# One step or two for an inverse square root: Ln and Exp on ScalarE against Sqrt on ScalarE and a reciprocal on VectorE

## The chip, the cores and the metric

The kernel runs on one NeuronCore of a Trainium2 chip. The metric is the device time of one execution in microseconds (us). The core has a matrix engine (TensorE, PE in the profile, with its weight loads as PEld), three engines for elementwise work (VectorE, DVE; ScalarE, ACT; GpSimd, POOL), a queue engine for transfers (SyncE, SP), and on-chip memory: SBUF, and 8 PSUM banks of 128x512 fp32 that only TensorE fills by products.

## The reference, cut to what matters

Four blocks stand one behind the other on a sequence of 512 tokens with 1024 features, all in fp32: two blocks of the same form (`l` = 0, 1), one "even" and one "odd" block. The first two are

```
hn = rms_norm(h, attn_norm[l]);  proj = hn @ w_in[l]
y_a = rwkv7_mixer(proj part)       # kk = kk * rsqrt(max(sum(kk*kk), 1e-24)); group norm with rsqrt(var + eps)
y_b = retention_mixer(proj part)   # y * rsqrt(mean(y*y) + eps) per head
y_c = mla_mixer(proj part)         # rms_norm of two latents, then softmax attention
h = h + concat(y_a, y_b, y_c) @ w_out[l]
hn = rms_norm(h, ffn_norm[l]);  h = h + (silu(gate) * up) @ w_down[l]
```

The even block is a gated convolution and a recurrence (sigmoid, tanh, exp, sqrt) with a norm before and after, the odd block a gated linear attention (GLA) of four heads with a norm per head, and again a norm before and after. So the kernel takes 29 inverse square roots of whole 128x512 tiles: per layer one of `attn`, one each of the latents (`mqs`, `mkvs`), two `kks` (the length of the removal key), two `rss` (retention), two `yvar` (group norm), one of `ffn`; then `even`, `final`, `even_post`, `odd`, four `gss` (one per GLA head) and `odd_post`.

## The kernel before, in words

Features lie on the 128 partitions, tokens along the free dimension, so an activation is 8 tiles of 128x512. Each weight matrix is streamed as slabs of up to 128x2048 into a ring of two slots. A slab is split into two parts before use: ScalarE copies it rounded into `ring_high` (line 1235), VectorE subtracts to get `ring_low` (line 1696), and TensorE makes three products per tile from the parts (lines 582 to 584). `prepare(name)` on both engines makes the parts of a slab and of the next one; the parts have two slots as well, so the high part of a slab waits until TensorE is through with the one two before it. Activations are split in the same way (`high`, `low`, `gained_low`: lines 1241, 1703, 1708).

Every engine runs one program in the order in which it is written, with waits on semaphores between them: there is no scheduler. A product takes the next of 8 banks (`group`), and waits for the release of the bank's last user. A norm is not applied ahead of the product: the squares are summed over the partitions by a product with ones (`norm_sum`), ScalarE turns the sum into `rstd`, and VectorE multiplies the results of the products by it (`scaled`, line 1671; `scale_bank`, line 1677).

The inverse root is `exp(-0.5 * ln(x))`: two passes of ScalarE (`inverse_root`, lines 1210 and 1212), and three for `kks` (`inverse_length`, lines 1218 to 1222, where Relu and a tiny bias keep the argument positive). Whoever uses it waits for the count of the last pass (`taken(key)`). Ln and Exp are in one table set of ScalarE, and the kernel asks for that set by hand ahead of time in places where it has left it:

```
act.preload_act_table_set(ROOTS)
```

It stands ahead of the `attn` root, ahead of the attention scores, behind the `vgate` sigmoids of layer 1, ahead of `even`, behind the even block, and behind the gates `gr` of the odd block. All other table loads are put in by the compiler, directly at the instruction that needs them, so behind that instruction's waits.

VectorE's order around the roots matters. In `retention`/`rwkv` of a layer it runs: the scores of heads 0 and 1 times the decay (line 1993), `removal_key()` (line 1953, needs `kks`), scores of heads 2 and 3 with `keys()` within them (lines 1960 to 1965), `decayed()` (lines 1971 to 1981), the `rss` gating (lines 2003, 2005), the bonus (line 2010), the low parts of two slabs (line 1696), then the masks of the triangular inverse (lines 2023 to 2029), on which TensorE's first `T1` product (line 822) waits. In the odd block it runs `gla_states(hd)` (from line 2298), `gla_cum`, `gla_decayed(hd)` (to line 2283), `gla_gated(hd)` (lines 2333, 2337; needs `gss`) for the heads in turn; ScalarE runs `gla_logs` (Exp, Ln, lines 1563, 1565), `gla_exps` (Exp, lines 1573 to 1575), `gla_out` and the root in turn.

Of the kernel before, what the change touches and what calls it, by code (L numbers as in the profile page):

```python
# [23 lines left out]
ACT = mybir.ActivationFunctionType  # L24
# [5 lines left out]
P = 128  # L30
# [32 lines left out]
TINY = 1e-24  # L63
ROOTS = "natural_log_exp_and_others"
# [283 lines left out]
def two_blocks(nc, x_in, pos_in, slabs_in, par_in, small_in, gates_in, con_in, out):  # L348
    with ExitStack() as ctx:
# [33 lines left out]
        epsilon = sb("epsilon", [P, 5])  # L383
# [813 lines left out]
        def _(act):  # L1197
# [16 lines left out]
            def inverse_length(key, to):  # L1214

                act.wait_ge(psum_ready, finished(key))
                b = bank(key)
                f(to, b[:, :], ACT.Relu, bias=epsilon[:, 4:5]).then_inc(cnt.up(act_done), 1)
                act.wait_ge(cnt.sem, cnt.value)
                f(to, to, ACT.Ln, bias=epsilon[:, 2:3]).then_inc(cnt.up(act_done), 1)  # L1220
                act.wait_ge(cnt.sem, cnt.value)
                f(to, to, ACT.Exp, scale=-0.5).then_inc(cnt.up(act_released), 1)
# [32 lines left out]
            act.wait_ge(epsilon_ready, cnt.next(epsilon_ready, 5))  # L1255

            for l in range(DEPTH):
# [18 lines left out]
                act.preload_act_table_set(ROOTS)  # L1276
                inverse_root(("ss", ("attn", l)), rstd[:, :], D)
# [12 lines left out]
                inverse_root(("mqs", l), A(51)[:, 0, :], Q_RANK)  # L1290
                inverse_root(("mkvs", l), A(52)[:, 0, :], KV_RANK)
# [51 lines left out]
                act.preload_act_table_set(ROOTS)  # L1343
# [28 lines left out]
                for hp in range(2):  # L1372
                    inverse_length(("kks", l, hp), A(31 + hp)[:, 0, :])
                for m in range(4):
                    copy_out(("ot", l, m), A(4 + m)[:, 0, :])
                if l:
# [4 lines left out]
                    act.preload_act_table_set(ROOTS)  # L1381
# [9 lines left out]
                for hp in range(2):  # L1391
                    inverse_root(("rss", l, hp), A(hp)[:, 0, :], 64)
# [43 lines left out]
                for hp in range(2):  # L1436
                    inverse_root(("yvar", l, hp), A(51 + hp)[:, 0, :], RW_HD, 1)
# [13 lines left out]
                inverse_root(("ss", ("ffn", l)), rstd[:, :], D)  # L1451
# [35 lines left out]
            act.preload_act_table_set(ROOTS)  # L1487
            inverse_root(("ss", "even"), rstd[:, :], D, 3)
            inverse_root(("ss", "final"), A(28)[:, 0, :], D)
# [40 lines left out]
            act.preload_act_table_set(ROOTS)  # L1530

            def outputs(name, tag, slab_of, base):
# [11 lines left out]
                inverse_root(("ss", tag), A(52)[:, 0, :], D)  # L1544
# [8 lines left out]
            inverse_root(("ss", "odd"), rstd[:, :], D)  # L1553
# [44 lines left out]
            act.preload_act_table_set(ROOTS)  # L1598
# [16 lines left out]
            def gla_inverse_root(hd):  # L1615
                inverse_root(("gss", hd), A(GLA_DEV)[:, 0, :], GLA_DV)
# [13 lines left out]
            gla_inverse_root(0)  # L1630
# [4 lines left out]
            gla_inverse_root(1)  # L1635
            gla_highs(0)
            gla_out(2)
            gla_inverse_root(2)
# [4 lines left out]
            gla_inverse_root(3)  # L1643
# [5 lines left out]
        def _(dve):  # L1649
# [4 lines left out]
            def sum_squares(before=None):  # L1654
                acc = A(51)[:, 0, :]
                for m in range(DT):
# [8 lines left out]
                    else:  # L1665
                        cp(acc, sq).then_inc(cnt.up(sig), 1)

# [42 lines left out]

            for n, eps in enumerate((EPS, RW_GN_EPS, TINY, EPS * EPS, -TINY)):
                dve.memset(epsilon[:, n:n + 1], eps).then_inc(cnt.up(epsilon_ready), 1)
# [78 lines left out]
            for l in range(DEPTH):  # L1791
# [37 lines left out]
                dve.wait_ge(*taken(("ss", ("attn", l))))  # L1829
# [44 lines left out]
                dve.wait_ge(*taken(("mqs", l)))  # L1874
# [3 lines left out]
                dve.wait_ge(*taken(("mkvs", l)))  # L1878
# [635 lines left out]
```

## Time and profile before

| | |
|---|---|
| time of three runs | 2212.07, 2213.51, 2215.99 us (median 2213.51) |
| the profiled execution | 2215.99 us, its span 2214.2 us |
| mean granted TensorE clock | 0.968 |
| busy: TensorE products | 2056.8 us, 93% of the span |
| busy: VectorE / ScalarE / GpSimd | 1157.4 us (52%) / 804.8 us (36%) / 89.9 us (4%) |
| transfers | 75 GB/s on average |
| chain of work that ended last | TensorE 79%, VectorE 11%, ScalarE 7% |
| table loads on ScalarE | 53, 1.283 us each |

The span runs from the first to the last instruction. A busy share is a mean over stages with different limits. A releaser ("<-DVE ring_low L1696") is what ended an engine's idle time.

### The profile page before, as it was taken

How to read it: one execution, taken by the hardware profiler on the slowest of the kernel's cores; microseconds unless marked ns; L12 is line 12 of the kernel's file. 1: busy time of each engine (PE TensorE's matmuls, PEld its weight loads, DVE VectorE, ACT ScalarE, POOL GpSimd, SP SyncE). 2: the span in 40 equal slices, each digit the busy share in tenths (PEclk: the TensorE clock that was granted, in tenths of full speed). 3: DMA queues.
4: the chain of work that ended last, by engine and by line, in shares of the span. 5: the costliest groups of instructions: out<-in, count | busy, mean ns of one | idle time of the engine just before them, and what ended most of it. 6: DMA issues, size and time to landing. Idle time of an engine off the chain costs nothing.

```text
span 2214.2 us, 29462 instructions
## 1 busy us (share of the span) xinstructions
PE 2056.8 (93%) x12698; PEld 1665.6 (75%) x12698; DVE 1157.4 (52%) x1547; ACT 804.8 (36%) x1086; POOL 89.9 (4%) x61
## 2 busy tenths in 40 slices
PE   6998789999999999878799999999999979799886
PEld 5786587888888887648688888887777768588665
DVE  7355645543444535555454334467666642553853
ACT  3245523322223324552332222244545442333232
POOL 4010110000000001012000000000000000200000
PEclk9999999999999999988999999999999989899988
DMA  5220001222322322001022232233222222132010
GB/s 200 105 79 1 31 12 57 95 83 98 114 90 79 110 104 74 6 1 41 21 95 95 85 115 95 73 122 120 76 96 76 95 76 84 41 114 77 1 39 38
DMA packets 25472, 166.81 MB, mean 75 GB/s; under 512 B 2816, under 2 KB 3072, under 8 KB 9472
## 3 DMA queue, kind: packets, MB, share of 16 engines
q1 hardware_dynamic: 25344, 164.93, 21.5%
q8 instruction: 101, 1.65, 0.3%
q14 instruction: 27, 0.22, 0.0%
HBM read 162.82 MB, written 2.10 MB: 74 GB/s over the span
## 4 chain that ended last, share of the span: by engine, by line
PE 79%; DVE 11%; ACT 7%; issue 3%; DMA 0%; POOL 0%; DVEq 0%; SPq 0%; ACTq 0%; POOLq 0%
PE bank L582 22%; PE bank L584 22%; PE bank L583 21%; PE bank L608 4%; PE bank L822 3%; DVE ring_low L1696 2%; PE bank L729 2%; ACT ring_high L1235 1%; PE bank L716 1%; DVE arena L2174 1%; ACT arena L1498 1%; PE bank L1156 1%; PE bank L836 1%; PE bank L791 1%; ACT arena L1353 0%
## 5 line engine op out<-in xcount | busy, mean ns | idle before, releaser
L582 PE MATMUL bank<-arena_split,ring_high 128*128 128x512 f32 x2252 | 892.8, 396 | 57.8 <-DVE ring_low L1696 40.8
L583 PE MATMUL bank<-arena_split,ring_high 128*128 128x512 f32 x2252 | 882.2, 392 | 0.0
L584 PE MATMUL bank<-arena_split,ring_low 128*128 128x512 f32 x2252 | 881.8, 392 | 0.0
L582 PEld LDWEIGHTS bank<-arena_split,ring_high 128*128 128x128 f32 x2252 | 426.4, 189 | 161.9 <-DVE ring_low L1696 35.2
L583 PEld LDWEIGHTS bank<-arena_split,ring_high 128*128 128x128 f32 x2252 | 426.5, 189 | 92.2 <-issue 4.3
L584 PEld LDWEIGHTS bank<-arena_split,ring_low 128*128 128x128 f32 x2252 | 426.1, 189 | 89.6
L1696 DVE TENSOR_TENSOR ring_low<-ring,ring_high 128x2048 fp32r<-128x2048 f32 (+3 forms) x161 | 344.3, 2140 | 160.3 <-ACT ring_high L1235 159.5
L1235 ACT ACTIVATE ring_high<-ring 128x2048 fp32r<-128x2048 f32 (+3 forms) x161 | 284.3, 1768 | 385.6 <-PE bank L584 383.1
L1253 ACT ACTIVATE arena<-bank 128x512 f32<-128x512 f32 x72 | 43.1, 599 | 259.6 <-DVE bank L1677 259.5
L1204 ACT ACTIVATE arena<-bank 128x512 f32<-128x512 f32 (+3 forms) x113 | 58.4, 532 | 182.7 <-PE bank L584 98.0
L1677 DVE TENSOR_TENSOR bank<-bank,rstd 128x512 f32<-128x512 f32 x72 | 50.2, 697 | 89.9 <-PE bank L584 89.9
L2121 DVE TENSOR_TENSOR arena<-arena,bank 128x512 f32<-128x512 f32 x44 | 30.3, 688 | 119.4 <-PE bank L584 117.8
L608 PE MATMUL bank<-arena 128*128 128x512 f32 (+8 forms) x256 | 89.8, 509 | 1.4 <-ACT arena L1380 1.3
L1703 DVE TENSOR_TENSOR arena_split<-arena,arena_split 128x512 fp32r<-128x512 f32 x94 | 61.5, 688 | 53.1 <-ACT arena_split L1241 53.0
L608 PE MATMUL bank<-arena,con 128*128 128x512 f32 (+1 forms) x122 | 63.5, 648 | 10.3 <-DVE arena L1664 4.3
L1671 DVE TENSOR_TENSOR arena<-bank,rstd 128x512 f32<-128x512 f32 (+1 forms) x43 | 29.6, 689 | 61.0 <-PE bank L584 60.8
L582 PE MATMUL bank<-ring_high,arena_split 128*128 128x256 f32 (+1 forms) x208 | 61.4, 295 | 0.0
L584 PE MATMUL bank<-ring_high,arena_split 128*128 128x256 f32 (+1 forms) x208 | 60.6, 291 | 0.0
L583 PE MATMUL bank<-ring_low,arena_split 128*128 128x256 f32 (+1 forms) x208 | 60.5, 291 | 0.0
L822 PEld LDWEIGHTS bank<-arena 64*64 64x64 f32 x1792 | 56.3, 141 | 5.2 <-issue 5.1
L822 PE MATMUL bank<-arena 64*64 64x64 f32 x1792 | 57.0, 225 | 2.7 <-issue 2.6
L1737 DVE TENSOR_TENSOR h<-h,bank 128x512 f32<-128x512 f32 x32 | 22.0, 687 | 71.0 <-PE bank L584 70.9
(288 smaller groups left out, 1833.0 us busy)
## 6 DMA issues: line engine op xcount, KB each, us to landing
ring<-slabs_in SPq DMA_DIRECT2D x122, 1024.0 KB, 4.9
ring<-slabs_in SPq DMA_DIRECT2D x32, 704.0 KB, 4.1
con<-con_in SPq DMA_DIRECT2D x1, 2176.0 KB, 10.1
h<-x_in SPq DMA_DIRECT2D x4, 512.0 KB, 8.4
out<-h SPq DMA_DIRECT2D x4, 512.0 KB, 2.6
ring<-slabs_in SPq DMA_DIRECT2D x3, 512.0 KB, 3.5
ring<-slabs_in SPq DMA_DIRECT2D x2, 768.0 KB, 4.7
arena<-gates_in SPq DMA_DIRECT2D x1, 1536.0 KB, 8.8
```

Of the source, the lines that this page charges most:

```text
L582: pe.matmul(out, weight[0], right[0], start=start, stop=False)
L583: pe.matmul(out, weight[0], right[1], start=False, stop=False)
L584: return pe.matmul(out, weight[1], right[0], start=False, stop=stop)
L608: mm = pe.matmul(b[out_rows, 0:N], w, r, start=(k == 0), stop=(k == len(weights) - 1))
L729: mm = pe.matmul(b[:, i * 64:(i + 1) * 64], p[:, j * P:(j + 1) * P], A(39 + j)[:, 0, hd * 64:(hd + 1) * 64], start=(i == 0 and j == 0), st ...
L822: mm = pe.matmul(bk[rows_of(s), block(hp, j)], A(left)[at], A(right)[at], start=(hp == 0 and j == 0), stop=(hp == 1 and j == NT - 1))
L1204: f(dst, b[rows, 0:n], func, scale=scale).then_inc(cnt.up(act_released), 1)
L1235: f(ring_high[:, n % SLOTS, 0:cols], ring[:, at % SLOTS, 0:cols], ACT.Copy).then_inc(cnt.up(slab_high_ready), 1)
L1253: f(dst, bank(key)[:, :], ACT.Silu).then_inc(cnt.up(act_released), 1)
L1677: tt(b[:, :], b[:, :], rstd[:, :], MUL).then_inc(cnt.up(scaled_ready), 1)
L1696: tt(ring_low[:, n % SLOTS, 0:cols], ring[:, at, 0:cols], ring_high[:, n % SLOTS, 0:cols].bitcast(F32), SUB).then_inc(cnt.up(slab_split), 1)
L1703: tt(R(dst), src, R(high).bitcast(F32), SUB).then_inc(cnt.up(parts_ready), 1)
```

## The change

Each root becomes Sqrt on ScalarE (`deviation`) and a reciprocal on VectorE in the same tile (`invert`, `invert_norm`), placed where VectorE waited for the root before. `inverse_length` goes the same way, with a maximum on VectorE between the two. All six requests for the table set are removed.

```diff
-            def inverse_root(key, to, n, eps=0):
+            def deviation(key, to, n, eps=0):
 
                 act.wait_ge(psum_ready, finished(key))
                 b = bank(key)
-                f(to, b[:, :], ACT.Ln, bias=epsilon[:, eps:eps + 1], scale=1.0 / n).then_inc(cnt.up(act_done), 1)
-                act.wait_ge(cnt.sem, cnt.value)
-                f(to, to, ACT.Exp, scale=-0.5).then_inc(cnt.up(act_released), 1)
...
+                f(to, b[:, :], ACT.Sqrt, bias=epsilon[:, eps:eps + 1],
+                  scale=1.0 / n).then_inc(cnt.up(act_released), 1)
...
-                act.preload_act_table_set(ROOTS)
-                inverse_root(("ss", ("attn", l)), rstd[:, :], D)
+                deviation(("ss", ("attn", l)), rstd[:, :], D)
...
                 for hp in range(2):
-                    inverse_length(("kks", l, hp), A(31 + hp)[:, 0, :])
+                    deviation(("kks", l, hp), A(31 + hp)[:, 0, :], 1, 2)
...
+            def invert(key, t):
+
+                dve.wait_ge(*taken(key))
+                dve.reciprocal(A(t)[:, 0, :], A(t)[:, 0, :]).then_inc(cnt.up(dve_done), 1)
+                dve.wait_ge(cnt.sem, cnt.value)
+
+            def invert_norm(tag):
+
+                dve.wait_ge(*taken(("ss", tag)))
+                dve.reciprocal(rstd[:, :], rstd[:, :]).then_inc(cnt.up(dve_done), 1)
+                dve.wait_ge(cnt.sem, cnt.value)
...
-                dve.wait_ge(*taken(("ss", ("attn", l))))
+                invert_norm(("attn", l))
...
                     for hp in range(2):
                         dve.wait_ge(*taken(("kks", l, hp)))
+                        ts(A(31 + hp)[:, 0, :], A(31 + hp)[:, 0, :], 1e-12, None, MAX).then_inc(cnt.up(dve_done), 1)
+                    dve.wait_ge(cnt.sem, cnt.value)
+                    for hp in range(2):
+                        invert(("kks", l, hp), 31 + hp)
                         stt(A(31 + hp)[:, 0, :], k_(hp), pr(f"k_k{l}", hp), A(31 + hp)[:, 0, :], MUL, MUL).then_inc(cnt.up(dve_done), 1)
...
                 for hp in range(2):
-                    dve.wait_ge(*taken(("rss", l, hp)))
+                    invert(("rss", l, hp), hp)
...
             def gla_gated(hd):
 
-                dve.wait_ge(*taken(("gss", hd)))
+                invert(("gss", hd), GLA_DEV)
```

The other roots are edited in the same way: `mqs`, `mkvs`, `yvar`, `ffn`, `even`, `final`, `even_post`, `odd`, `odd_post`. The constant tile `epsilon` loses one column.

## Rows read from the trace of the kernel before

**Rows 1.** Groups of VectorE by shape: count | busy us, mean ns | idle before.
```profile
L1935 DVE RECIPROCAL stat<-stat 128x4 f32<-128x4 f32 x16 | 2.7, 168 | 0.0
L1769 DVE RECIPROCAL splus<-splus 128x16 f32<-128x16 f32 x1 | 0.3, 252 | 0.0
...
L1779 DVE TENSOR_TENSOR splus<-splus,stat 128x16 f32<-128x16 f32 x7 | 1.2, 175 | 0.2
...
L1671 DVE TENSOR_TENSOR arena<-bank,rstd 128x512 f32<-128x512 f32 x40 | 27.6, 689 | 59.8 <-PE bank L584 59.7
L1843 DVE TENSOR_SCALAR arena<-arena,omu 128x512 f32<-128x512 f32 x14 | 6.8, 488 | 0.5
```

**Rows 2.** Groups of ScalarE by shape: the two passes of a root.
```profile
L1210 ACT ACTIVATE arena<-bank,epsilon 128x512 f32<-128x512 f32 x19 | 13.0, 683 | 34.8 <-PE bank L608 34.6
L1212 ACT ACTIVATE arena<-arena 128x512 f32<-128x512 f32 x19 | 12.0, 631 | 0.6
```

**Rows 3.** Timeline of ScalarE: start us, duration us; a table load in the even block.
```profile
1520.18 1.28 ACT L1511 ACT_TABLE_LOAD   x1
1521.47 0.63 ACT L1511 ACTIVATE arena<-arena 128x512 f32<-128x512 f32 x1
```

**Rows 4.** Timeline of VectorE and TensorE behind the first norm; idle time in brackets.
```profile
52.16 2.28 DVE L1696 TENSOR_TENSOR ring_low<-ring,ring_high 128x2048 fp32r<-128x2048 f32 x1
...
55.19 0.39 PE L582 MATMUL bank<-arena_split,ring_high 128*128 128x512 f32 x1
```

**Rows 5.** Timeline of VectorE behind `yvar` and `ffn` of layer 0.
```profile
355.47 0.69 DVE L1737 TENSOR_TENSOR h<-h,bank 128x512 f32<-128x512 f32 x1 [10.82 <-PE bank L584]
...
398.59 0.70 DVE L1677 TENSOR_TENSOR bank<-bank,rstd 128x512 f32<-128x512 f32 x1 [5.61 <-PE bank L584]
```

**Rows 6.** Timeline of TensorE at the first attention scores of layer 0.
```profile
180.37 0.48 PE L716 MATMUL bank<-con,arena 128*128 128x128 f32 x1 [3.01 <-ACT arena L1353]
```

**Rows 7.** Stretches: from:to, length, busy us of each engine, PEclk, DMA share, GB/s.
```profile
core 0: us, PE busy (x) PEld busy (x) DVE busy (x) ACT busy (x) POOL busy (x), PEclk, DMA share, GB/s
247.20:265.10 17.90, 10.14 (x51) 4.58 (x48) 17.62 (x26) 8.29 (x10) 4.26 (x2) 0.99 0.00 1
265.10:278.80 13.70, 11.12 (x258) 9.61 (x260) 13.60 (x17) 6.63 (x12) 3.57 (x2) 0.87 0.39 154
...
1894.20:1898.20 4.00, 3.93 (x9) 3.14 (x10) 4.00 (x5) 1.78 (x4) 1.88 (x3) 0.50 0.06 25
```

**Rows 8.** Timeline of layer 1: removal key, GpSimd beside it, last mask, first `T1`.
```profile
975.35 4.82 DVE L1953 SCALAR_TENSOR_TENSOR arena<-arena,par 128x512 f32<-128x512 f32 x2
...
974.52 2.35 POOL L2410 TENSOR_TENSOR arena<-arena 128x1024 f32<-128x1024 f32 x1 [94.68 <-ACT arena L1380]
...
1009.87 0.68 DVE L2029 TENSOR_TENSOR arena<-arena,con 128x512 f32<-128x512 f32 x1
...
1012.10 0.37 PE L822 MATMUL bank<-arena 64*64 64x64 f32 x2
```

**Rows 9.** Timeline of VectorE and TensorE at the entry of the even block.
```profile
1494.64 5.39 DVE L2147 SCALAR_TENSOR_TENSOR h<-h,par,arena 128x512 f32<-128x512 f32 x8 [0.55 <-ACT arena L1212]
...
1501.95 2.33 DVE L2190 SCALAR_TENSOR_TENSOR arena<-arena,par 128x512 f32<-128x512 f32 x3
...
1509.05 0.59 PE L608 MATMUL bank<-arena 128*128 128x512 f32 x1
```

**Rows 10.** Timeline of TensorE behind `even_post` and behind `odd`.
```profile
1894.27 0.77 PE L582 MATMUL bank<-arena_split,ring_high 128*128 128x512 f32 x1 [6.22 <-DVE arena_split L1708]
...
1925.33 0.80 PE L582 MATMUL bank<-arena_split,ring_high 128*128 128x512 f32 x1 [5.62 <-DVE ring_low L1696]
```

**Rows 11.** Timeline of the GLA heads and of the last norm, all engines.
```profile
2091.95 0.80 PE L1136 MATMUL bank<-arena 64*128 64x256 f32 x2 [4.03 <-DVE arena L2298]
...
2114.42 0.69 ACT L1210 ACTIVATE arena<-bank,epsilon 128x512 f32<-128x512 f32 x1 [1.07 <-PE bank L608]
...
2120.68 0.80 PE L1136 MATMUL bank<-arena 64*128 64x256 f32 x2 [5.24 <-DVE arena L2298]
...
2139.54 0.75 DVE L2333 SCALAR_TENSOR_TENSOR arena<-arena,par 128x512 f32<-128x512 f32 x1 [10.24 <-ACT arena L1212]
...
2200.95 0.75 DVE L2230 SCALAR_TENSOR_TENSOR arena<-arena,par 128x512 f32<-128x512 f32 x1 [2.66 <-ACT arena L1212]
```

More of the change, by code:

```diff
@@ L1253, in scaled_silu @@
                 f(dst, bank(key)[:, :], ACT.Silu).then_inc(cnt.up(act_released), 1)
-            act.wait_ge(epsilon_ready, cnt.next(epsilon_ready, 5))
+            act.wait_ge(epsilon_ready, cnt.next(epsilon_ready, 4))
             for l in range(DEPTH):
@@ L1289, in _ @@
                 prepare(f"in{l}_rq")
-                inverse_root(("mqs", l), A(51)[:, 0, :], Q_RANK)
-                inverse_root(("mkvs", l), A(52)[:, 0, :], KV_RANK)
+                deviation(("mqs", l), A(51)[:, 0, :], Q_RANK)
+                deviation(("mkvs", l), A(52)[:, 0, :], KV_RANK)
                 prepare(f"in{l}_rk")
@@ L1391, in _ @@
                 for hp in range(2):
-                    inverse_root(("rss", l, hp), A(hp)[:, 0, :], 64)
+                    deviation(("rss", l, hp), A(hp)[:, 0, :], 64)
                 prepare(f"out{l}_0")
@@ L1436, in _ @@
                 for hp in range(2):
-                    inverse_root(("yvar", l, hp), A(51 + hp)[:, 0, :], RW_HD, 1)
+                    deviation(("yvar", l, hp), A(51 + hp)[:, 0, :], RW_HD, 1)
                 act.wait_ge(mix_rw_ready, cnt.next(mix_rw_ready))
@@ L1450, in _ @@
                 prepare(f"gu{l}_0")
-                inverse_root(("ss", ("ffn", l)), rstd[:, :], D)
+                deviation(("ss", ("ffn", l)), rstd[:, :], D)
                 def ff_high(j):
@@ L1486, in _ @@
             prepare("even_xa_za0")
-            act.preload_act_table_set(ROOTS)
-            inverse_root(("ss", "even"), rstd[:, :], D, 3)
-            inverse_root(("ss", "final"), A(28)[:, 0, :], D)
+            deviation(("ss", "even"), rstd[:, :], D, 3)
+            deviation(("ss", "final"), A(28)[:, 0, :], D)
             def recurrence(m):
@@ L1552, in _ @@
                 f(A(m)[:, 0, :], h[:, m, :], ACT.Square).then_inc(cnt.up(residual_square_ready), 1)
-            inverse_root(("ss", "odd"), rstd[:, :], D)
+            deviation(("ss", "odd"), rstd[:, :], D)
             for m in range(4):
@@ L1872, in _ @@
                 dve.wait_ge(con_loaded, 16)
-                dve.wait_ge(*taken(("mqs", l)))
+                invert(("mqs", l), 51)
                 for m in range(QT):
@@ L1877, in _ @@
                         MUL, MUL).then_inc(cnt.up(latent_ready), 1)
-                dve.wait_ge(*taken(("mkvs", l)))
+                invert(("mkvs", l), 52)
                 for m in range(KVT):
@@ L2088, in _ @@
                 for hp in range(2):
-                    dve.wait_ge(*taken(("yvar", l, hp)))
+                    invert(("yvar", l, hp), 51 + hp)
                     y = A(49 + hp)[:, 0, :]
@@ L2102, in _ @@
                 prepare(f"gu{l}_0")
-                dve.wait_ge(*taken(("ss", ("ffn", l))))
+                invert_norm(("ffn", l))
                 def ff_low(j):
@@ L2141, in _ @@
             prepare("even_xa_za0")
-            dve.wait_ge(*taken(("ss", "even")))
+            invert_norm("even")
             rstd_squared = A(52)[:, 0, :]
             tt(rstd_squared, rstd[:, :], rstd[:, :], MUL).then_inc(cnt.up(dve_done), 1)
-            dve.wait_ge(*taken(("ss", "final")))
+            invert(("ss", "final"), 28)
             for m in range(DT):
@@ L2224, in post_norm @@
                     prepare("odd_qk0")
-                dve.wait_ge(*taken(("ss", tag)))
+                invert(("ss", tag), 52)
                 gained = []
@@ L2238, in _ @@
             post_norm("even_post", "even_post", residual_ready, lambda m: f"even_out{m}", 16, "odd_pre")
-            dve.wait_ge(*taken(("ss", "odd")))
+            invert_norm("odd")
             cp(stat[:, 0, 0:1], stat[:, 1, 0:1]).then_inc(cnt.up(rstd_token_ready), 1)
```

32 lines of the change are left out of this document (9 added, 23 removed).

## The prediction, made before the result was known

> **What bounds the kernel now.** I read the page first: TensorE is busy 93% of the span and carries most of the chain that ended last, VectorE is busy only half. That says that spare VectorE time exists, not that it lies where new work goes. So the second step is to walk the timeline at each of the 29 roots and to ask three things: what VectorE does right behind the root, who waits for that, and how long the waiting engine would have been busy anyway. The groups by shape give the prices, the stretches show where VectorE works without a gap. In the long runs of slab products TensorE is the bound and VectorE idles between its jobs [rows 5]. In the mixers and between blocks it is the other way round: TensorE stands still until a VectorE instruction is through [rows 10, 11], and in retention and RWKV VectorE is busy 17.62 of 17.90 us and 13.60 of 13.70 us [rows 7]. A time that VectorE gains or loses there goes straight into the end.
>
> **The price of a reciprocal.** The kernel has reciprocals, but none of 512 columns. 4 columns take 168 ns and 16 take 252 ns: 7.0 ns per column, 3.7 us for 512 [rows 1]. An ordinary 16-column operation takes 175 ns, of which some 158 are fixed (the slope between 16 and 512 columns is 1.04 ns); with that fixed part the reciprocal costs 94/16 = 5.9 ns per column, 3.2 us for 512 [rows 1]. I take r = 3.5 us. The lower bound is an ordinary one-source pass, 0.49 us [rows 1]; that the cost does grow faster speaks against it. So 29 reciprocals and four maxima (0.49 us each) put some 103 us on VectorE.
>
> **ScalarE.** It loses 25 Exps of 0.63 us and two of three passes at four `kks`, some 21 us [rows 2]. Against that, Sqrt lies in another table set than Exp: in the even block a Sqrt behind an Exp has a load of 1.28 us ahead of it [rows 3]. By walking the order of functions I count 8 requested loads gone and 30 new ones: `attn` 2, scores 2, `kks` 2, `rss` of layer 1 1, `even` 1, `even_post` 1, `gss` 2, and in GLA 15 in `gla_logs` and 4 in `gla_exps`, if the compiler gives Exp and Ln separate sets when nothing asks for the common one. 53 become 75. ScalarE as a whole gains 7 us of work, which at 36% busy matters only where a load stands behind a wait that others wait for.
>
> A load in the row takes 1.28 us and the activation begins 0.01 us behind its end [rows 3]; I charge 1.28. The Trainium skill (ScalarE: Activation LUTs, What ACT_TABLE_LOAD costs) has a drain of about 1.38 us on top of each switch, 2.66 us in all. The row does not show it; with six loads on the path the sum would be 8 us higher by the page, an estimate that I do not use.
>
> **Rule for one root on the path.** The consumer started 1.38 us after ScalarE began (0.69 + 0.63 and two hand-overs of about 0.03) [rows 2]. Now it starts after 0.69 + r + 0.08 = 4.27 us: 2.9 us later, 4.2 us with a load in between.
>
> **The places in turn.**
> 1. `attn` of layer 0: requested load and new load fall in the same place, so VectorE is 2.9 us late. It has no gap until the low part at 52.16 us, which ends at 54.44; TensorE takes that slab at 55.19 [rows 4]. Now it ends at 57.3: +2.2 us. In layer 1 VectorE idles between the slabs: 0.
> 2. `mqs`, `mkvs`, `yvar`, `ffn`, both layers: 0. Behind `yvar` VectorE idles 10.8 us against 2r - 0.6 = 6.4 us more, while TensorE works off held products; behind `ffn` 5.6 us against 2.9 us [rows 5]. Behind the latents TensorE has two slabs ahead. Without this cover each would cost 3 to 7 us.
> 3. Scores: the requested load lay under other work; the new one sits behind the wait for the first score, where TensorE already waits 3.0 us for ScalarE [rows 6]. +1.3 us, twice: 2.6 us.
> 4. `removal_key`, layer 0: 2r + 2 x 0.49 = 8.0 us in the gapless chain up to the first `T1` product [rows 7], on which TensorE waits: +8.0 us. Queued behind it are the other scores, `keys`, `decayed`, and through them GpSimd and TensorE's transposes.
> 5. `rss`, layer 0: in the same chain, +7.0 us [rows 7].
> 6. `removal_key`, layer 1: the same 8.0 us, but here its two products take 4.82 us in place of twice 0.7 while GpSimd works on SBUF beside them [rows 8]. The reciprocals push them out of that time, so I take 3.4 us off: +4.6 us (bounds 4.6 to 8.0).
> 7. `rss`, layer 1: +7.0 less 1.6 us, since the last mask ended at 1010.55 and TensorE began `T1` at 1012.10 [rows 8]: +5.4 us.
> 8. `even` and `final`: a load and two reciprocals delay the eight products at 1494.64 by 7.3 us. The convolution ended at 1504.28, TensorE reached the gates that need it at 1509.05, 4.8 us later [rows 9]: +2.5 us. The loop behind is bound by TensorE and keeps the 2.5.
> 9. `even_post`: TensorE waits there for VectorE [rows 10]. The new load hides under VectorE's own low part, so r is what is added: +3.5 us.
> 10. `odd`: same wait [rows 10], no load: +2.9 us.
> 11. GLA: TensorE waits for `gla_states`, which is queued behind `gla_gated` [rows 11]. Head 0: the load in `gla_exps(2)` +0.9, the root with its load +4.2; head 1: the load in `gla_exps(3)` +0.8, the root with its load +4.2 (from 2114.42); head 2: no load, +2.8 (VectorE had waited 10.2 us for it) [rows 11], which reaches TensorE through ScalarE's `gla_out(3)`. Head 3 lies under held products: 0. Sum 12.9 us. The loads in `gla_logs` fall under `gla_states`: 0. If Exp and Ln share a set, the 0.9 and 0.8 vanish.
> 12. `odd_post`: nothing stands behind it but the last sweep [rows 11]: +2.9 us.
>
> Sum: 2.2 + 2.6 + 8.0 + 7.0 + 4.6 + 5.4 + 2.5 + 3.5 + 2.9 + 12.9 + 2.9 = 54.5 us.
>
> **The clock.** Behind the 6.2 us gap of `even_post` the granted clock is 0.50 for the next 4 us (1.2 in place of 2.4 GHz) [rows 7, 10]. Most of the places above have that already. At three (`T1` of layer 0, the gates, the output products of the odd block) it would be new; 4 us at half the clock lose 2 us where TensorE is the bound. I add 3 us (bounds 0 and 8).
>
> Together +57.5 us. The profiled execution would go from 2215.99 to 2273.5 us; it is 2.5 us above the median of the three runs, so a median of 2271 us (+2.6%).
>
> **Rivals.**
> A. *The reciprocal is iterative and costs eight passes.* Eight times the ordinary 1.04 ns per column, 8.3 ns [rows 1], makes 512 columns 4.4 us, 0.9 more than taken. 17 reciprocals are on the path (1 `attn`, 4 `kks`, 4 `rss`, 2 in `even`, `even_post`, `odd`, 3 `gss`, `odd_post`): +15 us, 2286 us. The two reciprocal rows give 7.0 at most [rows 1], against it. Chance 15%. The Trainium skill (VectorE: DVE Perf Modes, First, the fixed hardware budget) says that the hardware repeats its divide step eight times, which is this rival; the rows lie a little below it.
> B. *The chains give part back.* In 4 to 8 a delay of VectorE may run into waits that do not move (banks released by ScalarE, GpSimd's work), as the 1.6 us in 7 did. If a third of those 27.5 us and the clock term go, 2259 us. Chance 15%.
> C. *The reciprocal is an ordinary pass*, 0.5 to 0.7 us. Then 17 x 2.9 = 49 us fall away and some 6 to 11 us stay: 2222 us. For it only that no wide one is in the trace. Chance 5%.
> D. *Not slower: VectorE's idle half takes all reciprocals.* Wherever VectorE idles at least 3.5 us ahead of its next released job, as at `ffn`, nothing is added. If that held at all 17, only the loads (2.6 + 1.7 + 2.6) less the saved Exps (about 5 x 0.6) would stay, +4 us, within the 0.2% (4.4 us) that a measurement of this kernel can tell. It decides from a gap of 3.5 us on; the gapless stretches speak against it [rows 7]. Chance 2%.
> My own case has 63%, its own range 2261 to 2281. The range to hold 8 in 10 leaves out C, D and the far end of A: 2252 to 2289 us. Slower by over 0.2%: 97%; the same 2%; faster 1%.
>
> **What would show it.** The profile after should show 29 reciprocals of 128x512 at 3.2 to 3.7 us on VectorE, about 1260 us of VectorE work, 75 table loads (60 if Exp and Ln share a set); `T1` of layer 0 starting some 19 us later than at 277.7; the gap ahead of the products behind `even_post` near 9.8 us and behind `odd` near 8.5 us; TensorE without a new gap behind `ffn` and `yvar`. The prediction is wrong if r is outside 3.2 to 3.8 us, if the removal key and `rss` together move `T1` by under 10 us, or if the clock falls in stretches where it was full.

## The result and the profile after

The changed kernel took 2263.56 us (median of 4, 2258.64 to 2276.31) against 2212.79 for the kernel before: ratio 1.024, interval 1.021 to 1.0268, slower by 2.4% or 51 us. Measured a second time (experiment 12) it gave 1.0214 (1.0193 to 1.0236), 47 us. The forecast was 2271 us, its range 2252 to 2289. The profiled execution took 2263.33 us with a span of 2261.5 us, 47.3 more than before. One execution each of experiments 3 and 5 took 2661 and 2666 us at a granted clock of 0.74 and is left out of their ratios.

From the profile's page, busy time by engine, and the groups of VectorE by shape (count | busy us, mean ns | idle before):
```profile
PE 2066.6 (91%) x12698; PEld 1672.7 (74%) x12698; DVE 1254.9 (55%) x1579; ACT 812.9 (36%) x1075; POOL 88.6 (4%) x61
...
L1652 DVE RECIPROCAL arena<-arena 128x512 f32<-128x512 f32 x23 | 77.0, 3348 | 23.4 <-ACT arena L1208 23.3
L1658 DVE RECIPROCAL rstd<-rstd 128x512 f32<-128x512 f32 x6 | 20.1, 3352 | 10.9 <-ACT rstd L1208 10.9
L1946 DVE TENSOR_SCALAR arena<-arena 128x512 f32<-128x512 f32 x4 | 3.7, 964 | 0.0
```
The 29 reciprocals take 3.35 us each (called r in the prediction), between the 3.2 and 3.7 worked out from [rows 1] and near the 3.5 taken. VectorE has 97 us more work and ScalarE 8 more; there are 75 table loads, as counted. The products are the same 12698, but they took 9.8 us more than before: that is the clock, whose mean fell from 0.968 to 0.956. The other 37.5 us are time in which TensorE does no product: waits, and the last sweep of VectorE.

Where the waits stand, from the timeline of TensorE (start us, duration us, then idle time and releaser in brackets). First the first `T1` product of the kernel before, then the changed kernel:
```profile
277.73 0.39 PE L822 MATMUL bank<-arena 64*64 64x64 f32 x5 [2.57 <-issue]
```
```profile
183.80 0.48 PE L714 MATMUL bank<-con,arena 128*128 128x128 f32 x1 [4.29 <-ACT arena L1338]
...
296.25 0.45 PE L820 MATMUL bank<-arena 64*64 64x64 f32 x8 [1.46 <-issue]
...
1921.57 0.77 PE L580 MATMUL bank<-arena_split,ring_high 128*128 128x512 f32 x1 [9.61 <-DVE arena_split L1701]
...
1955.35 0.80 PE L580 MATMUL bank<-arena_split,ring_high 128*128 128x512 f32 x1 [8.35 <-DVE ring_low L1689]
...
2129.93 0.80 PE L1134 MATMUL bank<-arena 64*128 64x256 f32 x2 [7.00 <-DVE arena L2295]
...
2162.83 0.80 PE L1134 MATMUL bank<-arena 64*128 64x256 f32 x2 [7.96 <-DVE arena L2295]
```
The scores wait 4.29 us instead of 3.01 [rows 6], `T1` of layer 0 starts 18.5 us later (296.25 against 277.73), the gap behind `even_post` is 9.61 instead of 6.22 and behind `odd` 8.35 instead of 5.62 [rows 10], and the products ahead of GLA heads 1 and 2 wait 7.00 and 7.96 instead of 4.03 and 5.24 [rows 11].

To see where the time went in, the 161 low parts of the weight slabs on VectorE serve as marks: the same mark is looked up in both traces, and the lateness between two marks is a stretch's share. All in us, against the one trace of before:

| stretch (time before) | predicted | after, 1st trace | of that, more idle time of TensorE | after, 2nd | keys only | GLA only | norms only |
|---|---|---|---|---|---|---|---|
| 23 to 134, `attn` layer 0 | 2.2 | 2.9 | 0.0 | 2.8 | 1.6 | 0.0 | 2.8 |
| 134 to 361, mixers layer 0 | 16.3 | 14.3 | 12.2 | 15.1 | 13.6 | 1.0 | -1.6 |
| 361 to 859 | 0 | 0.0 | 0.0 | -0.1 | 0.0 | -0.3 | -0.1 |
| 859 to 1118, mixers layer 1 | 11.3 | 7.4 | 10.9 | 11.8 | 7.1 | 0.9 | -5.6 |
| 1118 to 1531, entry of the even block | 2.5 | 0.0 | 0.6 | 0.0 | 0.0 | 0.0 | 0.0 |
| 1531 to 1844 | 0 | 0.1 | 0.0 | 0.9 | 0.1 | 0.9 | 1.1 |
| 1844 to 1934, `even_post`, `odd` | 6.4 | 6.4 | 6.1 | 4.7 | -0.1 | 0.6 | 4.4 |
| 1934 to 2172, GLA | 12.9 | 12.7 | 5.7 | 8.0 | -0.1 | 8.5 | 6.3 |
| 2172 to the end | 2.9 | 4.2 | 0.0 | 4.2 | 0.0 | 1.6 | 4.0 |

(The last three columns are experiments 1 to 3, in which only the named roots are changed. The first mark is 0.7 us earlier in the first trace and 0.25 us earlier in the second. Marks are instructions of VectorE, so a wait of TensorE of 0.6 us at the end of the fifth stretch shows as idle time and not yet as lateness.) The fourth column separates two things that the third adds up: what TensorE waited longer, and what its products took longer or shorter by the clock. In the first stretch all 2.9 us are slower products; in GLA 7.1 of the 12.7 are; in layer 1 the waits grew by 10.9 and faster products gave 3.6 back. Two more things are to be seen. Long stretches of slab products add nothing. And a stretch in which nothing was changed can still be 6 us later or earlier: the norms-only run is 6.3 us late in GLA, where it is the old code. That is the clock: TensorE's idle time there is 1.5 us shorter than before, its products take 7.8 us longer.

### The profile page after: what moved, and what is told of

Same layout as the page of the kernel before. It is cut to its first block, busy times and chain, and to the rows that moved or that the text cites. A ratio compares the mean times of both kernels' runs of the same rounds, so it can differ in the third digit from the quotient of the medians.

```text
span 2261.5 us, 29485 instructions
## 1 busy us (share of the span) xinstructions
PE 2066.6 (91%) x12698; PEld 1672.7 (74%) x12698; DVE 1254.9 (55%) x1579; ACT 812.9 (36%) x1075; POOL 88.6 (4%) x61
## 4 chain that ended last, share of the span: by engine, by line
PE 77%; DVE 13%; ACT 7%; issue 3%; DMA 0%; DVEq 0%; SPq 0%; ACTq 0%
PE bank L580 21%; PE bank L581 21%; PE bank L582 21%; PE bank L606 4%; PE bank L820 2%; DVE ring_low L1689 2%; DVE arena L1652 2%; PE bank L727 2%; ACT ring_high L1222 1%; PE bank L714 1%; DVE arena L2171 1%; ACT arena L1481 1%; PE bank L1154 1%; DVE arena L1990 1%; PE bank L808 1%
## 5 line engine op out<-in xcount | busy, mean ns | idle before, releaser
L580 PEld LDWEIGHTS bank<-arena_split,ring_high 128*128 128x128 f32 x2252 | 427.7, 190 | 167.5 <-DVE ring_low L1689 37.5
L1652 DVE RECIPROCAL arena<-arena 128x512 f32<-128x512 f32 x23 | 77.0, 3348 | 23.4 <-ACT arena L1208 23.3
L1228 ACT ACTIVATE arena_split<-arena 128x512 fp32r<-128x512 f32 x94 | 54.6, 622 | 28.7 <-DVE arena L2092 20.8
```

What stands on the lines that cost most here:

```text
L580: pe.matmul(out, weight[0], right[0], start=start, stop=False)
L1228: f(R(dst), src, ACT.Copy).then_inc(cnt.up(high_ready), 1)
L1652: dve.reciprocal(A(t)[:, 0, :], A(t)[:, 0, :]).then_inc(cnt.up(dve_done), 1)
```

## The experiments

**1. The keys only.** `kks` and `rss` as in the change (maxima included), all else as before, the common set asked for again behind `rss`:
```diff
-                    inverse_length(("kks", l, hp), A(31 + hp)[:, 0, :])
+                    deviation(("kks", l, hp), A(31 + hp)[:, 0, :], 1, 2)
...
-                    inverse_root(("rss", l, hp), A(hp)[:, 0, :], 64)
+                    deviation(("rss", l, hp), A(hp)[:, 0, :], 64)
...
```


> The new way only at kks and rss of both layers (8 roots, four maxima); the scores' table load stays as before. Theory as predicted (steps 4 to 7): 8.0 + 7.0 + 4.6 + 5.4 = 25 us slower. Theory corrected by the trace of the changed kernel, where the mixers came out 14.3 and 7.4 us later, of which the scores' load is 1.3 each: 19 us. Rival (the idle half of VectorE takes the reciprocals): under 5 us.


Measured: ratio 1.0114 (1.0098 to 1.013), 25 us (22 to 29). Its trace has 13.6 and 7.1 us in the two mixers. So half of the loss sits in two places of each layer. The interval holds the 25 and the 22.6 of its own trace, and shuts out the 5 us of the rival, the 17 that would be left if the chains gave a third back (rival B), and the 19 that I had read off the first trace of the change, because there layer 1 came out low (7.4 against 11.8 in the second).

**2. GLA only.** `gss` as in the change, the compiler's loads in the heads:
```diff
-                inverse_root(("gss", hd), A(GLA_DEV)[:, 0, :], GLA_DV)
+                deviation(("gss", hd), A(GLA_DEV)[:, 0, :], GLA_DV)
...
```


> The new way only at the four gss roots, with the compiler's own table loads in the GLA heads as in the changed kernel. Theory (step 11): 12.9 us slower; the trace of the changed kernel has 12.7 there. Rival (the heads' delay is given back under held products): under 5 us.


Measured: ratio 1.0044 (1.0031 to 1.0057), 10 us (7 to 13), 8.5 us in the GLA stretch of its trace: less than the 12.9, which lies at the edge of the interval. The timeline of ScalarE, VectorE and TensorE at head 0 says why:
```profile
2088.91 1.28 ACT L1218 ACT_TABLE_LOAD   x1
2090.21 0.69 ACT L1218 ACTIVATE arena<-bank,epsilon 128x512 f32<-128x512 f32 x1
2090.93 3.35 DVE L1677 RECIPROCAL arena<-arena 128x512 f32<-128x512 f32 x1 [1.61 <-ACT arena L1218]
2097.99 0.80 PE L1136 MATMUL bank<-arena 64*128 64x256 f32 x2 [7.00 <-DVE arena L2310]
...
2130.16 0.80 PE L1136 MATMUL bank<-arena 64*128 64x256 f32 x2 [8.21 <-DVE arena L2310]
```
The load began at once behind the copy that ended at 2088.90, in the 1.07 us in which ScalarE used to wait for the sum (the row at 2114.42 in [rows 11] shows the same wait at the next head). It moved the root by only 0.24 us (2090.21 against 2086.90, this part of the trace being 3.07 us later). The gap grew by 2.97 us, not by 4.2, and the head by 3.0, not by 5.1; at the next head the gap grew by 2.97 too (8.21 against 5.24). The loads between the Exp and Ln of the next head stood beside the reciprocal and what VectorE does behind it, and cost nothing. At head 2 the delay does reach TensorE through `gla_out(3)`, but with 1.0 us; behind that gap the products run at half the clock, where before they did not. First the row of before, then this run's, each with the stretch behind it:
```profile
2147.61 0.67 PE L608 MATMUL bank<-arena,con 128*128 128x512 f32 x1 [1.22 <-ACT arena L1613]
2147.00:2151.00 4.00, 3.39 (x11) 2.18 (x12) 2.29 (x4) 1.83 (x4) 0.00 (x0) 1.00 0.88 336
...
2156.70 1.19 PE L608 MATMUL bank<-arena,con 128*128 128x512 f32 x1 [2.21 <-ACT arena L1618]
2156.00:2162.00 6.00, 5.30 (x9) 2.87 (x10) 5.26 (x5) 1.28 (x3) 0.00 (x0) 0.50 0.67 231
```
The three waits of the heads are 2.97 + 2.97 + 0.99 = 6.9 us.

**3. The norms only.** `attn`, `even`, `final`, `even_post`, `odd`, `odd_post`:
```diff
-            inverse_root(("ss", "odd"), rstd[:, :], D)
+            deviation(("ss", "odd"), rstd[:, :], D)
...
```


> The new way only at attn, even, final, even_post, odd and odd_post (7 roots); the rest as before. Theory as predicted (steps 1, 8, 9, 10, 12): 2.2 + 2.5 + 3.5 + 2.9 + 2.9 = 14 us slower. Corrected by the trace of the changed kernel (the even block 0, its table load lies ahead of the last wait; the odd block and the end 1.5 us more by the clock): 13 us. If the parts add up, this run, the keys and the GLA run, plus 2.6 us for the scores' loads, give the 47 to 51 us of the whole change.


Measured: ratio 1.009 (1.0067 to 1.0113), 20 us (15 to 25), from three executions; the profiled one has 11.4. The 13 to 14 us expected lie below the interval, so this expectation missed, and no run says what the rest is. The difference between the two figures shows the limit of such a split: the trace has 6.3 us in GLA, which this kernel leaves as it was, and gains 7 us in mixers it leaves as they were. The window in GLA (from:to, length, busy us of each engine, granted clock, DMA share, GB/s):
```profile
2079.00:2085.00 6.00, 6.00 (x30) 6.00 (x29) 4.18 (x7) 2.34 (x5) 0.00 (x0) 0.50 0.00 0
```
Half the clock, where the same work of before ran at 1.00:
```profile
2069.00:2082.00 13.00, 10.18 (x78) 8.78 (x76) 12.55 (x22) 4.57 (x10) 0.00 (x0) 1.00 0.00 1
```
Experiments 1, 2 and 3 and 2.6 us for the scores sum to 57 us, the whole change to 47 to 51: within the uncertainty of three differences the parts add up, and no large term is missing.

**4. The covered places only.** `mqs`, `mkvs`, `yvar`, `ffn` of both layers, 10 of 29 roots:
```diff
-                inverse_root(("ss", ("ffn", l)), rstd[:, :], D)
+                deviation(("ss", ("ffn", l)), rstd[:, :], D)
...
-                dve.wait_ge(*taken(("ss", ("ffn", l))))
+                invert(("ss", ("ffn", l)), rstd[:, :])
...
```


> The kernel before with the new way (Sqrt on ScalarE, reciprocal on VectorE) only at mqs, mkvs, yvar and ffn of both layers: 10 of the 29 roots, 33.5 us of reciprocals on VectorE. Theory (a reciprocal counts only where VectorE has no gap behind it; step 2 of the prediction): no change against before, within 2 us. Rival (VectorE's time counts wherever it lies): 10 x 2.75 = 27 us slower.


Measured: ratio 0.9993 (0.9983 to 1.0003). 33 us of reciprocals cost nothing. The rival's 27 us are excluded. (`attn` is left as it was, and yet this trace is 2.7 us late there: see step 1 below.)

**5. An ordinary pass in place of the reciprocal.** The kernel leaves out the inversion, so its result is another one; the instructions and their order stay:
```diff
-                dve.reciprocal(A(t)[:, 0, :], A(t)[:, 0, :]).then_inc(cnt.up(dve_done), 1)
+                ts(A(t)[:, 0, :], A(t)[:, 0, :], 0.05, None, MIN).then_inc(cnt.up(dve_done), 1)
...
```


> The changed kernel with each of its 29 reciprocals replaced by an ordinary one-source pass over the same tile (a minimum with a constant), everything else as it is: Sqrt, table loads, hand-overs, maxima. It leaves out the inversion, so the values behind the roots are others. Theory (the reciprocal's 3.35 us is the price): 17 of them lie on the path and each gets some 2.8 us shorter, so 48 us of the 51 go, and the kernel comes out within 0 to 8 us of the kernel before. Rival (the second engine and the compiler's table loads are the price, the reciprocal is mostly hidden): still 25 us or more slower than before.


Measured: ratio 1.0013 (1.0 to 1.0026), 3 us. The groups of VectorE:
```profile
L1652 DVE TENSOR_SCALAR arena<-arena 128x512 f32<-128x512 f32 x23 | 9.7, 422 | 25.3 <-ACT arena L1208 25.2
```
2.93 us less at each of 29 places took 48 of the 51 us. The second engine, the hand-over, the maxima, the ordinary passes and all 75 table loads, less the Exps that are saved, are together worth 3 us. This is the run that names the cause. That 17 places x 2.93 = 50 us comes so near is in part luck: three of the 17 (`attn`, and the two of the even block) turn out below to cost next to nothing, and the slower products went too (2056.8 us of products in this trace, as before).

**6. and 7. Eight more reciprocals, covered and in the chain.** Three in a row instead of one, at the second `yvar` and at `ffn` (6), or at the second `kks` and second `rss` (7):
```diff
-                dve.reciprocal(A(t)[:, 0, :], A(t)[:, 0, :]).then_inc(cnt.up(dve_done), 1)
-                dve.wait_ge(cnt.sem, cnt.value)
+                for _ in range(3 if key[0] in ('kks', 'rss') and key[-1] == 1 else 1):
+                    dve.reciprocal(A(t)[:, 0, :], A(t)[:, 0, :]).then_inc(cnt.up(dve_done), 1)
+                    dve.wait_ge(cnt.sem, cnt.value)
```


> The changed kernel with three reciprocals in a row in place of one at the second yvar and at ffn of both layers (8 more, 26.8 us of VectorE; three inversions give the same value as one, up to rounding). Theory (only the idle time behind the place counts): behind the second yvar of layer 0 VectorE has 4.7 us idle in the trace of the changed kernel, behind ffn 1.5 us; the 6.7 us more at each are cut by these, so at most 2.0 + 5.2 us per layer, 14 us in all, and less where TensorE has held products: 4 to 14 us slower than the changed kernel, 55 to 65 us slower than before. Rival (VectorE's time counts in full): 27 us slower than the changed kernel, 78 us than before.

> The same 8 more reciprocals, 26.8 us, but at the second kks and the second rss of both layers. Theory (these lie in the gapless chain ahead of T1): the whole 26.8 us count, some 78 us slower than before, 92 at most with a lower clock. Rival (the chain gives part back: rival B of the prediction): two thirds of it, 18 us, 69 us slower than before.


Measured: 1.0281 (1.0253 to 1.0309) and 1.0338 (1.0312 to 1.0364) against before, so 62 and 75 us, or 9 to 15 and 22 to 27 us more than the change. The same 26.8 us of VectorE cost a third to a half at the one place, and four fifths or more at the other. In run 6 waits stand behind the second `yvar` of both layers that were not there, 2.99 us in layer 0, and in layer 1:
```profile
1124.35 0.50 PE L580 MATMUL bank<-arena_split,ring_high 128*128 128x512 f32 x1 [2.50 <-DVE arena_split L1698]
```
Behind `ffn` TensorE waits no longer than in the change. In run 7 `T1` of layer 0 starts 13.6 us later than in the change when counted from the first product of the removal key (305.57 - 250.54 against 296.25 - 254.77), the 4 x 3.35 = 13.4 of the theory. In layer 1 TensorE's two waits for VectorE grow by 6.8 us each (from 11.16 and 5.61 to 17.93 and 12.39). So in the chain the extra time counts in full up to `T1`; what the timed runs lack of 26.8 us this pair can't attribute, and the 69 us of the rival stand just at the edge of the interval (69 to 81 us): it is the waits that speak against it.

**8. Without the maxima.**
```diff
-                        ts(A(31 + hp)[:, 0, :], A(31 + hp)[:, 0, :], 1e-12, None, MAX).then_inc(cnt.up(dve_done), 1)
```


> The changed kernel without the four maxima with 1e-12 at kks (they change nothing on this data). Theory: the two of layer 0 took 0.76 us for both, the two of layer 1 beside GpSimd's work 2.94 us; without them the next thing in GpSimd's time is the first reciprocal. If a reciprocal is not stretched by GpSimd, the kernel gets 0.8 + 2.9 = 3.7 us faster than the changed kernel; if it is stretched (rival: the slowdown beside GpSimd moves on to whatever stands there), only 0.8 to 1.5 us. The layer 1 reciprocal in the trace decides: 3.35 us or longer.


Measured: 1.0202 (1.0176 to 1.0228), 45 us slower than before: 3 to 8 us better than the change by its two measurements, too uncertain for a size. The trace decides the question asked. First the change, VectorE and GpSimd in layer 1, then run 8:
```profile
991.26 2.94 DVE L1946 TENSOR_SCALAR arena<-arena 128x512 f32<-128x512 f32 x2
994.24 3.35 DVE L1652 RECIPROCAL arena<-arena 128x512 f32<-128x512 f32 x1
...
989.08 2.36 POOL L2407 TENSOR_TENSOR arena<-arena 128x1024 f32<-128x1024 f32 x1 [92.84 <-ACT arena L1365]
991.52 2.40 POOL L2409 TENSOR_TENSOR arena<-arena 128x1024 f32<-128x1024 f32 x1
```
```profile
995.07 3.34 DVE L1652 RECIPROCAL arena<-arena 128x512 f32<-128x512 f32 x1
...
993.00 2.36 POOL L2403 TENSOR_TENSOR arena<-arena 128x1024 f32<-128x1024 f32 x1 [95.13 <-ACT arena L1365]
995.43 2.34 POOL L2405 TENSOR_TENSOR arena<-arena 128x1024 f32<-128x1024 f32 x1
```
In the change the two maxima beside GpSimd took 2.94 us, in layer 0 0.76. Without them the second GpSimd pass (995.43 to 997.77) lies wholly within a reciprocal, and this takes 3.34 us: it is not stretched, and neither is GpSimd.

**9. Table sets asked for by hand.** The change plus three requests of the common set:
```diff
+                act.preload_act_table_set("natural_log_exp_and_others")
                 act.wait_ge(praw_used, cnt.next(praw_used, 3))
...
+            act.preload_act_table_set("natural_log_exp_and_others")
             gla_logs(3)
...
```


> The changed kernel with the common set of Exp and Ln asked for again by hand at three places: ahead of the scores, ahead of the GLA heads and behind the root of head 0. Theory (steps 3 and 11): the scores' load lies under other work again, 2 x 1.3, and gla_exps(2) and gla_exps(3) lose the loads that stood between their functions, 0.9 + 0.8: 4.3 us faster than the changed kernel, 46 to 48 us slower than before. Rival (table loads are the main price of the change): 20 us or more faster than the changed kernel.


Measured, with 67 table loads for 75: 1.0231 (1.0208 to 1.0255): no gain that can be told from the change. The rival's 20 us are excluded. The 4.3 us expected are too few to be told either. The local effect is there; the load lies under other work and the scores wait 3.01 us again:
```profile
180.58 1.28 ACT L1329 ACT_TABLE_LOAD   x1
...
183.20 0.47 PE L714 MATMUL bank<-con,arena 128*128 128x128 f32 x1 [3.01 <-ACT arena L1339]
```

**10. and 11. The root in one ScalarE pass.** The experiments say that what counts is the time from the sum to the finished root. One function gives it in one pass:
```diff
+                f(to, b[:, :], ACT.Abs_reciprocal_sqrt, bias=epsilon[:, eps:eps + 1], scale=1.0 / n).then_inc(cnt.up(act_released), 1)
...
```


> The kernel before with ONE ScalarE pass (Abs_reciprocal_sqrt) in place of Ln and Exp at attn, mqs, mkvs, even, final, even_post, odd and odd_post, its table set asked for by hand where the common set was asked for; the roots of kks, rss, yvar, ffn and gss stay as before. Theory: an Exp of 0.63 us and its hand-over leave the path at attn of layer 0, even_post, odd and odd_post: 4 x 0.65 = 2.6 us faster than before (0.12%), if the function takes 0.69 us like Ln. Rival (the extra table set brings loads onto the path): 0 to 3 us slower.

> The changed kernel with each Sqrt and reciprocal replaced by one ScalarE pass (Abs_reciprocal_sqrt), no VectorE step and no maxima at all, and the compiler's own table loads. Against e1_plain_pass (2.9 us slower than before) the 17 passes of some 0.45 us on VectorE and the maxima go: 6 to 9 us faster than that, so 3 to 6 us faster than before. Rival (in the chains of kks and rss ScalarE's own lateness, with its loads, replaces them): no change or slower than before.


Measured: 1.0001 (0.9985 to 1.0016) and 1.0014 (0.9996 to 1.0032). Both do away with the loss; neither beats the kernel before. In the first the waits shrank as expected, from 6.22 and 5.62 us [rows 10]:
```profile
1894.97 0.77 PE L583 MATMUL bank<-arena_split,ring_high 128*128 128x512 f32 x1 [5.27 <-DVE arena_split L1716]
...
1924.40 0.80 PE L583 MATMUL bank<-arena_split,ring_high 128*128 128x512 f32 x1 [4.96 <-DVE ring_low L1704]
```
but 2.6 us are 0.12%, below what 12 executions can tell. The second was expected to be 3 to 6 us faster and was not; its trace has -10.1 us, the timed median +3.4. A single trace is not a size.

**12. The change once more.**


> The changed kernel once more, unaltered, for a second trace of it. Theory (how often TensorE's clock is granted at half differs from one execution to the next; the waits do not): T1 of layer 0 starts within 0.5 us of 296.25, the gaps behind even_post and odd and ahead of the two GLA heads' products have the same length as in the first trace, but TensorE's busy time differs from 2066.6 us by several us, and the stretch at granted clock 0.50 from 2100 to 2112 in GLA need not be there. Rival (the half clock in GLA comes with the change): the same stretch at 0.50, and busy time within 1 us. Ratio to before 1.021 to 1.027 either way.


Measured: 1.0214 (1.0193 to 1.0236). The second trace, timeline of TensorE:
```profile
296.64 0.33 PE L820 MATMUL bank<-arena 64*64 64x64 f32 x4 [1.47 <-issue]
...
2129.49 0.80 PE L1134 MATMUL bank<-arena 64*128 64x256 f32 x2 [7.00 <-DVE arena L2295]
...
2161.35 1.22 PE L1134 MATMUL bank<-arena 64*128 64x256 f32 x4 [8.20 <-DVE arena L2295]
```
and the window from 2100 to 2114 in the first trace and in the second:
```profile
2100.00:2114.00 14.00, 13.69 (x52) 11.02 (x51) 11.69 (x20) 6.00 (x11) 0.00 (x0) 0.50 0.01 2
```
```profile
2100.00:2114.00 14.00, 12.21 (x95) 10.22 (x93) 13.40 (x24) 10.92 (x15) 0.00 (x0) 1.00 0.00 1
```
The waits are those of the first trace (7.00, and 8.20 for 7.96), the clock is not: the stretch at 0.50 is gone, and GLA costs 8.0 us instead of 12.7. In layer 1 it is the other way round, 11.8 instead of 7.4, of which 2.4 us are longer waits of TensorE and 2.0 slower products. So its busy time as a whole is 2064.6 us, only 2.0 us less than in the first trace, where several were expected. The theory holds in its main part: where the clock stays at 1.2 GHz differs between executions of one kernel.

## Why the prediction held, and where its steps missed

**The price of a reciprocal: right.** 3.35 us for a taken 3.5. Rival A is excluded (4.4 us), rival C too (an ordinary pass takes 0.42 us, run 5). The Trainium skill (VectorE: DVE Perf Modes, First, the fixed hardware budget) has eight repeats of the divide step, which at the 1.04 ns per column of [rows 1] would be 8.3 ns; the rows show 3350/512 = 6.5 ns with the fixed part in it, so the measurement stands below that rule.

**Step 1, `attn` of layer 0: the number came out, the wait did not.** 2.9 us for 2.2, but TensorE waits no longer than before in this stretch (3.4 us in both traces). The lateness is all there before the low part is awaited, in products from 44 us on that ran at half the clock. The stretch from 44 to 48 us, before, changed, then runs 4 and 2, which leave this root alone:
```profile
44.00:48.00 4.00, 3.83 (x17) 3.17 (x18) 3.56 (x11) 2.19 (x2) 0.00 (x0) 1.00 0.69 240
44.00:48.00 4.00, 4.00 (x11) 3.08 (x10) 3.93 (x7) 0.81 (x1) 0.00 (x0) 0.50 0.73 262
...
44.00:48.00 4.00, 3.63 (x9) 2.86 (x10) 3.56 (x11) 2.38 (x2) 0.00 (x0) 0.50 0.63 227
44.00:48.00 4.00, 3.48 (x15) 2.86 (x16) 3.58 (x10) 2.51 (x3) 0.00 (x0) 1.00 0.66 213
```
VectorE's low part did start 3.0 us later, as forecast, but TensorE was itself 2.9 us late by then; the step took its arrival as fixed. In runs 6, 7 and 9, where the granted clock of these 4 us was 0.57 to 0.60, the product that needs the low part does wait 0.5 us. This is run 9:
```profile
57.88 0.50 PE L580 MATMUL bank<-arena_split,ring_high 128*128 128x512 f32 x1 [0.53 <-DVE ring_low L1692]
```
So the wait exists, and the slower products covered it. What it costs when the clock does not fall there at all no run shows.

**Step 2, the covered places: right,** by run 4 and the 0.0 of the long stretches.

**Step 3, the scores' load: right,** 4.29 against 3.01 us, undone by run 9. Here the load stood behind a wait; as it turned out, not everywhere (steps 8 and 11).

**Steps 4 and 5, layer 0: right.** VectorE took 8.90 us from 250.59 to 259.49 for what had taken 1.32, +7.6 for 8.0, and +6.8 for `rss` (7.0). `T1` came 18.5 us later (19 forecast). Some 2 us of it were then given back: in the 18 us from 315 us on the granted clock of before was 0.81, in the changed kernel it was 1.00 in the same work (332 to 350 us).

**Step 6, `removal_key` of layer 1: mechanism right, size too small.** The two products did leave GpSimd's time (0.75 us each for 4.82 together), but the maxima moved into it and took 2.94 us for 0.98. Together +6.3 us (11.08 for 4.75) against 4.6, inside the bounds.

**Step 7, `rss` of layer 1: the slack was read off the wrong mask.** VectorE was 6.8 us later. Of this 2.6 us were given back, not 1.6. VectorE and TensorE before, then in the changed kernel:
```profile
1008.66 0.69 DVE L2029 TENSOR_TENSOR arena<-arena,con 128x512 f32<-128x512 f32 x1
1008.60 3.57 PE L608 MATMUL bank<-arena,small 64*128 64x512 f32 x4
1012.10 0.37 PE L822 MATMUL bank<-arena 64*64 64x64 f32 x2
...
1037.56 0.68 DVE L2026 TENSOR_TENSOR arena<-arena,con 128x512 f32<-128x512 f32 x1
1035.07 1.98 PE L606 MATMUL bank<-arena,small 64*128 64x512 f32 x4
1038.35 0.47 PE L820 MATMUL bank<-arena 64*64 64x64 f32 x9 [1.29 <-issue]
```
In the changed kernel `T1` starts 0.1 us behind the first head's second mask (1038.24) and ahead of the last one, which runs from 1038.76; so it is the first head's masks that it needs, as in layer 0 before (277.62 and 277.73). Before, that mask was done at 1009.35 and `T1` came 2.75 us later without any wait, behind four products that took 3.57 us where they now take 1.98 (granted clock 0.73 from 1006 to 1012 us). So the slack was 2.75 less 0.1 us, and 1.6 of it came from the clock.

**Step 8, the even block: wrong, 0.8 for 2.5.** The load was taken to stand between wait and root, and as an addition. But a load stood there before too, requested by hand (row at 1489.23), and the compiler's takes its place. Timeline of ScalarE before:
```profile
1489.23 1.28 ACT L1487 ACT_TABLE_LOAD   x1
1492.02 0.69 ACT L1210 ACTIVATE rstd<-bank,epsilon 128x512 f32<-128x512 f32 x1 [1.51 <-PE bank L608]
```
Timeline of ScalarE, VectorE and, last, TensorE in the changed kernel:
```profile
1513.02 1.28 ACT L1208 ACT_TABLE_LOAD   x1
1515.81 0.69 ACT L1208 ACTIVATE rstd<-bank,epsilon 128x512 f32<-128x512 f32 x1 [1.50 <-PE bank L606]
...
1516.53 3.35 DVE L1658 RECIPROCAL rstd<-rstd 128x512 f32<-128x512 f32 x1 [0.32 <-ACT rstd L1208]
...
1520.53 3.35 DVE L1652 RECIPROCAL arena<-arena 128x512 f32<-128x512 f32 x1
1523.91 5.39 DVE L2144 SCALAR_TENSOR_TENSOR h<-h,par,arena 128x512 f32<-128x512 f32 x8
...
1533.64 0.67 PE L606 MATMUL bank<-arena 128*128 128x512 f32 x1 [0.64 <-issue]
```
The load ran first and the root waited afterwards. The delay was 29.27 - 23.8 = 5.5 us (the second number is the lateness already there), not 7.3, and the 4.8 us of cover took most of it: TensorE waits 0.64 us ahead of the gates (1533.64) and is 0.8 us later from there. In both traces of the changed kernel that stays so up to 1794 us of the time before; by 1824 us the first has given it back, so that the table has 0.0 and 0.1.

**Steps 9 and 10: right,** gaps of 9.61 and 8.35 us for 9.8 and 8.5 forecast.

**Step 11, GLA: the sum of 12.9 is too large.** The three waits are worth 6.9 us (run 2). Both loads at the roots were hidden but for 0.2 us each, though [rows 11] show the 1.07 us of idle time in front of the root that took them in; the 0.9 and 0.8 in `gla_exps` did not reach TensorE; and head 2 cost 1.0 us of wait for 2.8, with some 2 us of slower products behind it in the traces of run 2, run 12 and the first of the change. All in all TensorE's idle time in the stretch grew by 7.5 us in run 2, 6.2 in run 12 and 5.7 in the first trace; the rest of their 8.5, 8.0 and 12.7 us is slower products. Without runs 2 and 12 the step would have passed for right: that 12.7 met 12.9 is luck.

**Step 12: right,** the last sweep began 2.7 us later behind the last sum. The other 1.5 us of that stretch are clock.

**The clock term: near in size, wrong in place.** The local delays sum to 44.0 us: 0 (step 1) + 1.3 x 2 (3) + 14.4 (4, 5) + 10.5 (6, 7: 6.3 + 6.8 - 2.6) + 0.8 (8) + 3.4 + 2.7 (9, 10) + 6.9 (11) + 2.7 (12). The span grew by 47.3 us although the first mark came 0.7 us earlier, so 4.0 us are left for the clock where 3 were added. TensorE's products took 9.8 us longer, but slower products also filled part of the waits. They were not where the forecast had put them: the clock took 2.9 us at the first norm, 7.1 in GLA and 1.5 at the end, and gave back 3.6 in layer 1. So the prediction's own sign of being wrong, a clock that falls where it was full, came up twice in the first trace (44 to 48 us and 2100 to 2112 us, both 0.50). Neither comes with the change: the first is there in run 4 too, the second is gone in run 12. From one execution to the next the clock moves more than this: over 37 executions of the changed kernel those with a mean granted clock of 0.954 took 2274 to 2278 us, those with 0.961 to 0.963 took 2258 to 2259, some 20 us of spread, more than any of the twelve steps.

The forecast of +57.5 us stands against 47.3 in the trace: 6.0 too much in GLA, 2.2 at `attn`, 1.7 in the even block, 0.3 in the rest, with the clock and the earlier start. The range held because the large terms, the chains of the two mixers, were right. Of the rivals, B (the chains give parts back) is real with 2.6 us at `T1` of layer 1 and, by the clock, some 2 us behind that of layer 0, but not with a third: the keys alone cost 25 us (run 1). D fell with runs 1 and 7.

## What to carry to other kernels

A wide reciprocal takes as long as seven or eight ordinary one-source passes (3.35 against 0.42 to 0.49 us): before moving work to an engine that is "only half busy", go to each place and ask what that engine does right behind it and who waits; the same instruction cost nothing at 10 of the 29 places and its time in full at most of the others. Undo the suspected cost alone (an ordinary pass in its place) before blaming what came with it, here 22 more table loads: all that came with the reciprocal, less what the saved Exps give back, was worth 3 us. Before charging a table load, look for idle time of ScalarE in front of the instruction that needs it. And take the size of an effect of a few us from timed runs or from local gaps, never from the end of one trace; and ask of each delay whether it is a wait or a slower product.

## What the runs showed that was not expected

- A table load that the compiler places stood ahead of the wait at roots that have a single one (load at 1513.02, root at 1515.81 behind a wait for TensorE), and behind a wait at the scores, where several stand ahead of the instruction (load at 181.99, behind a wait of 2.11 us for VectorE). That the number of waits decides is a guess from these places; no run tests it. The next activation starts 0.02 us behind a load that ends last (2090.21 behind 2088.91 + 1.28). The Trainium skill (ScalarE: Activation LUTs, What ACT_TABLE_LOAD costs) adds a drain of about 1.38 us per switch; the rows of experiment 2 don't show it.
- Beside GpSimd's 128x1024 pass two one-source TENSOR_SCALAR passes took 2.94 us in place of 0.76, but a RECIPROCAL of the same tile took 3.34 for 3.35.
- The same stretch of the same kernel ran at granted clock 0.50 in one execution and at 1.00 in the next, and a kernel that leaves GLA alone lost 6.3 us there: the clock moves single stretches by 6 to 7 us.
